# A hybrid decoder layer: how the expert stage and the kernel's opening are begun

### What is the reference?

```python
D_MODEL, SEQ, N_EXPERTS, TOP_K, D_EXPERT = 1024, 256, 32, 4, 1024
...
    for l in range(DEPTH):                     # DEPTH = 1
        xn = rmsnorm(x, norm1_scale[l])
        x = x + hybrid_mixer(xn, w_in[l], ...)  # attention and RG-LRU, gated, then merged @ w_out
        xn = rmsnorm(x, norm2_scale[l])
        x = x + moe_ffn(xn, router_w[l], router_b[l], moe_w1[l], moe_b1[l], moe_w2[l], moe_b2[l])
    return rmsnorm(x, final_norm_scale)
...
def moe_ffn(xn, router_w, router_b, w1, b1, w2, b2):
    logits = xt @ router_w + router_b
    top_vals, top_idx = lax.top_k(logits, TOP_K)
    gates = jax.nn.softmax(top_vals, axis=-1)
    ...
    # for every expert e with its tokens tok and gates g:
    h = x_pad[tok] @ w1[e] + b1[e]             # 1024 -> 2048
    y = clamped_swiglu(h) @ w2[e] + b2[e]      # 1024 -> 1024
    acc = acc.at[tok].add(y * g[:, None])
```

### Which lines change?

- Opening: ScalarE loads its table and takes one root before it issues loads; it issues four of the eight vector loads, SyncE the other four. TensorE does 18 warming matmuls instead of 14, and transposes the first half of x ahead of the vectors.
- Mixer's end: `w_out` comes in four quarters of 1024 KB in slots of the expert ring, the high and low parts stay in the same slots, and SyncE hands each slot to an expert piece when its quarter is used.
- Routing: GpSimd makes the second half's product with the norm's scale instead of VectorE; the scale and router weights are loaded earlier; the normalized tokens are stored in another order of columns, so that the gather reads contiguous columns. Matmuls between logits and gather are reordered.
- First pair: the scatter of zeros and the writing of zeros are left out, second weights are loaded by halves and released one by one.
- All pairs: pieces of the first weights cover 512 rows of a matrix in two halves, each 16 KB contiguous per partition, instead of 256 rows whole; activations are stored in another order of columns.

`LONG_FROM` equals `LONG_TO`, so no load is longer than before, and the slots of the pieces are the same.

```diff
--- before.py
+++ after.py
...
-FIRST_SLOT_OF = [(10, 6, 8, 5, 7, 2, 0, 3, 1, 4, 9)[n % DEPTH] for n in range(EP * PAIR_CHUNKS)]
+FREED = (10, 6, 8, 5, 7, 2, 0, 3, 1, 4, 9)
+LONG_FROM, LONG_TO = EP, EP
+
+
+def first_round_pieces():
+
+    pieces = []
+    for i in range(EP):
+        if LONG_FROM <= i < LONG_TO:
+            pieces += [(i, js) for js in ((0, 2), (1, 3), (4, 6), (5, 7), (8,), (9,), (10,), (11,))]
+        else:
+            pieces += [(i, (j,)) for j in range(PAIR_CHUNKS)]
+    held = {slot: (-1, n) for n, slot in enumerate(FREED)}
+    slot_of, signal_of, fills, held_by = {}, {}, {}, []
+    count = dict.fromkeys(FREED, 0)
+    for i, js in pieces:
+        choices = [(u,) for u in range(DEPTH)] if len(js) == 1 else [(u, u + 1) for u in range(DEPTH - 1) if u != R - 1]
+        slots = min(choices, key=lambda us: (max(held[u] for u in us), min(held[u] for u in us)))
+        held_by.append([held[u] for u in slots])
+        count[slots[0]] += 1
+        for u, j in zip(slots, js):
+            held[u] = (i, j)
+            slot_of[i, j], signal_of[i, j], fills[i, j] = u, slots[0], count[slots[0]]
+    return pieces, slot_of, signal_of, fills, held_by, count
+
+
...
+        OUT_UNITS = (0, 3, 1, 4)
+        out_low = [place(f"out_low{q}", u * SLOT, [P, 2, D]) for q, u in enumerate(OUT_UNITS)]
+        out_high = [place(f"out_high{q}", u * SLOT + 2 * D, [P, 2, D]) for q, u in enumerate(OUT_UNITS)]
...
+            def rows(first, count, src):
+                sp_.dma_start(pv[first:first + count, :], src).then_inc(pv_in, 16)
+
+            rows(PV_BX, DC, rg_bx[0].rearrange("(c b) i -> c (b i)", b=2))
+            rows(PV_LAM, DC, rg_lambda[0].rearrange("(c p) -> c p", p=P))
+            rows(PV_GB, 2 * DC, gate_bias[0].rearrange("(c p) -> c p", p=P))
+            rows(PV_N2, DC, norm2_scale[0].rearrange("(c p) -> c p", p=P))
             sp_.dma_start(wf, w_in[0][:, F0:F0 + HEADS].rearrange("(k p) h -> p k h", p=P)).then_inc(wf_in, 16)
             sp_.dma_start(fb[:], f_bias.rearrange("a h -> h a")).then_inc(fb_in, 16)
...
                 if j < W1_CHUNKS:
-                    first = 2 * P * (j // 2)
+                    first = 4 * P * (j // 4)
                     sp_.dma_start(dst.rearrange("p (e n) -> p e n", e=1),
-                                  moe_w1[0, bass.ds(i * 2 + j % 2, 1), first:first + 2 * P, :]
-                                  .rearrange("e (p k) n -> p e (k n)", k=2)).then_inc(slot_full[s], 16)
+                                  moe_w1[0, bass.ds(i * 2 + j % 2, 1), first:first + 4 * P, :]
+                                  .rearrange("e (p h k) n -> p e h (k n)", h=2, k=2)[:, :, j // 2 % 2, :]) \
+                       .then_inc(slot_full[s], 16)
...
+                first_round_pair = isinstance(g, int) and g == 0
                 if j < W1_CHUNKS - 2:
-                    if isinstance(g, int) and g == 0:
+                    if first_round_pair:
                         sp_.wait_ge(w1_used, j + 1 if j < FINE_TO else FINE_TO // 2 + (j // 2 + 1))
                     else:
                         sp_.wait_ge(w1_used, g * (W1_CHUNKS // 2 - 1) + (FINE_TO // 2 + j // 2 + 1))
                 elif j < W1_CHUNKS:
                     sp_.wait_ge(hidden_full, g * 4 + 4)
+                elif first_round_pair and j < PAIR_CHUNKS - 1:
+                    sp_.wait_ge(w2_used, j - W1_CHUNKS + 1)
                 elif j < PAIR_CHUNKS - 2:
-                    sp_.wait_ge(w2_used, g + 1)
+                    sp_.wait_ge(w2_used, g + 3)
                 else:
                     sp_.wait_ge(y_full, g * 2 + 2)
...
+                for g, old in HELD_BY[n]:
+                    if g >= 0:
+                        wait_used(g, old)
+                if len(js) == 2:
+                    load_long(s, j, i)
+                elif (i == 0 and (j < FINE_TO or j >= W1_CHUNKS)) or (i == EP - 1 and j >= FINE_FROM):
+                    load_fine(s, j, i)
                 else:
-                    load(FIRST_SLOT_OF[n], j, i)
+                    load(s, j, i)
...
-                sp_.dma_start(chunk(n).rearrange("p k n -> p (k n)").rearrange("p (k n) -> p k n", k=4),
-                              w_out[0][j * NB:(j + 1) * NB, :].rearrange("(k p) n -> p k n", p=P)) \
-                   .then_inc(slot_full[n % RAW], 16)
-                if j == 0:
-                    wait_mix_chunk_used(sp_, CH_AP + 1)
-                    next_expert_load(5)
+            def load_out(q):
+                sp_.dma_start(ring[:, OUT_UNITS[q], 0:2 * D].rearrange("p (k n) -> p k n", k=2),
+                              w_out[0][q * 2 * P:(q + 1) * 2 * P, :].rearrange("(k p) n -> p k n", p=P)) \
+                   .then_inc(out_in[q], 16)
+
+            wait_mix_chunk_used(sp_, CH_AP + 1)
+            load_out(0)
+            next_expert_load(5)
+            wait_mix_chunk_used(sp_, CH_RP)
+            load_out(1)
+            load_out(2)
             wait_mix_chunk_used(sp_, CH_RP + 1)
+            load_out(3)
             next_expert_load(6)
-            wait_mix_chunk_used(sp_, CH_O)
-            next_expert_load(8)
-            wait_mix_chunk_used(sp_, CH_O + 1)
-            next_expert_load(EP * PAIR_CHUNKS)
+            for q, until in ((0, 7), (1, 8), (2, 9), (3, len(PIECES))):
+                if q < 3:
+                    sp_.wait_ge(out_used, q + 1)
+                else:
+                    b, before_ = use(U_O + 3)
+                    sp_.wait_ge(full[b], before_ + 1)
+                next_expert_load(until)
...
+            pool.wait_ge(bias_rows_ready, 4)
+            pool.wait_ge(norms_in, 16)
+            for h in range(2):
+                b, before_ = use(U_O + 2 + h)
+                pool.wait_ge(free[b], before_ + 1)
+                c = slice(h * NB, (h + 1) * NB)
+                pl.tensor_tensor(product[:, c], xs[:, 1, c], n2b[:, c], ALU.mult).then_inc(product_ready, 1)
...
-            for n in range(14):
+            for n in range(18):
                 mm(bank[7][:, :], ones[:], ones[:, 0:1].to_broadcast([P, NB]), start=True, stop=True)
             pe.wait_ge(ident_ready, 1)
-            pe.wait_ge(pv_in, 16 * 8)
-            tr(bank[5][:, 0:PV_ROWS], pv[:, :], ident[0:PV_ROWS, 0:PV_ROWS]).then_inc(pv_full, 1)
...
+                if t == 0:
+                    pe.wait_ge(pv_in, 16 * 8)
+                    tr(bank[5][:, 0:PV_ROWS], pv[:, :], ident[0:PV_ROWS, 0:PV_ROWS]).then_inc(pv_full, 1)
...
+            def out_rows(q, n):
+
+                t, half = n // 2, n % 2
+                b, before_ = use(U_O + n)
+                if q == 0:
+                    pe.wait_ge(free[b], before_)
+                if n == 0:
+                    pe.wait_ge(merged_ready, q + 1)
+                    split(2 * CH_O + q)
+                for j in range(2):
+                    k = 2 * q + j
+                    cols = slice(half * NB, (half + 1) * NB)
+                    last = mm3(bank[b][:, :], (mergedH[:, k, t * P:(t + 1) * P], mergedL[:, k, t * P:(t + 1) * P]),
+                               (out_high[q][:, j, cols], out_low[q][:, j, cols]), start=(k == 0), stop=(k == DC - 1))
+                if q == 3:
+                    last.then_inc(full[b], 1)
+                elif n == 3:
+                    last.then_inc(out_used, 1)
+
+            for q in range(2):
                 for n in range(4):
...
+                    out_rows(q, n)
+            for n in range(2):
+                for q in (2, 3):
+                    out_rows(q, n)
+            out_rows(2, 2)
+            transposed2(0, 0)
+            out_rows(2, 3)
+            transposed2(0, 1)
+            out_rows(3, 2)
+            out_rows(3, 3)
...
             pe.wait_ge(rw_ready, 1)
             logits(0, 0)
             logits(0, 1)
+            transposed2(1, 0)
             transposed2(1, 1)
-            pe.wait_ge(bias_ready, 1)
-            pe.wait_ge(bias_rows_ready, 4)
-            first_biases((0, 1))
             logits(1, 0)
             pe.wait_ge(consts_ready, 6)
             pe.wait_ge(mask_ready, 1)
             mm(bank[7][:, 0:E], before[:], mask[:, 0, :], start=True, stop=True).then_inc(pos0_full, 1)
             logits(1, 1)
-            pe.wait_ge(pos0_read, 1)
-            mm(bank[7][:, E:2 * E], ones[:], mask[:, 0, :], start=True, stop=False)
-
-            def gather_tokens(t):
-
-                for j in range(2):
+            pe.wait_ge(bias_ready, 1)
+            pe.wait_ge(bias_rows_ready, 4)
...
                     gather(r * EP + 1)
                 else:
+                    pe.wait_ge(first_sel, 1)
+                    gather_tokens(0, halves=(0,))
                     first_biases((2,))
-                    pe.wait_ge(first_sel, 1)
-                    gather_tokens(0)
                     pe.wait_ge(mask_ready, 2)
+                    mm(bank[7][:, E:2 * E], ones[:], mask[:, 0, :], start=True, stop=False)
                     mm(bank[7][:, E:2 * E], before[:], mask[:, 1, :], start=False, stop=True)
```

(149 more changed lines are left out.)

45 lines of the change are left out of this document (14 added, 31 removed).

### Where does the old version spend its time?

How to read it: one execution, slowest core, us unless ns; L and a number is a source line. 1 busy time by engine, 2 the same in 40 slices (tenths; PEclk the granted TensorE clock), 3 DMA queues, 4 the chain that set the end, 5 groups by cost and what they waited for, 6 DMA issues and landing times.

```text
span 1208.0 us, 14573 instructions
## 1 busy us (share of the span) xinstructions
PE 1130.1 (94%) x6038; PEld 602.7 (50%) x6038; DVE 392.3 (32%) x679; ACT 272.0 (23%) x459; POOL 77.7 (6%) x71
## 2 busy tenths in 40 slices
PE   8999999999999999998988989989898989798997
PEld 6998999996434344343434343434343434243432
DVE  5997765655221222111111111111111212121212
ACT  6566666333101021010101010101010202020102
POOL 2000014200000000000000000000000000000000
PEclk9999999999999999999999999999999999999999
DMA  8646355779999999999999999999999999999995
GB/s 265 210 140 251 112 196 212 288 266 387 427 419 426 426 426 427 428 426 429 426 429 426 426 427 428 425 426 428 426 428 427 428 427 426 427 428 426 428 421 204
DMA packets 55903, 449.86 MB, mean 372 GB/s; under 512 B 8192, under 2 KB 10336, under 8 KB 29984
## 3 DMA queue, kind: packets, MB, share of 16 engines
q1 hardware_dynamic: 54048, 447.69, 89.8%
q10 hardware_dynamic: 1792, 1.25, 0.4%
HBM read 447.87 MB, written 1.05 MB: 372 GB/s over the span
## 4 chain that ended last, share of the span: by engine, by line
issue 78%; PE 16%; POOL 3%; ACT 1%; DVE 1%; DMA 0%; ACTq 0%; POOLq 0%; DVEq 0%
PE bank L668 4%; PE bank L670 4%; PE bank L669 4%; POOL arena L651 2%; PE bank L1052 1%; PE bank L739 1%; PE bank L781 0%; PE bank L791 0%; DMA arena<-in_norm_scale 0%; PE bank L803 0%; POOL xnL L610 0%; PE bank L776 0%; ACTq L1115 0%; ACT high_w L1145 0%; POOL recL L633 0%
## 5 line engine op out<-in xcount | busy, mean ns | idle before, releaser
L993 PE MATMUL bank<-ring,arena 128*64 128x512 f32 x1184 | 354.5, 608 | 33.3 <-DMA ring<-in_moe_w 22.6
L993 PE MATMUL bank<-arena 128*64 128x512 f32 x864 | 282.1, 609 | 25.3 <-DMA arena<-in_moe_w 13.9
L993 PEld LDWEIGHTS bank<-ring,arena 128*64 128x64 f32 x1184 | 112.0, 140 | 194.9 <-issue 194.9
L993 PEld LDWEIGHTS bank<-arena 128*64 128x64 f32 x864 | 88.8, 140 | 147.8 <-issue 147.4
L1052 PE MATMUL bank<-arena 128*64 128x512 f32 x560 | 161.8, 597 | 0.0
L1052 PE MATMUL bank<-ring,arena 128*64 128x512 f32 x464 | 140.4, 597 | 0.0
L1361 ACT ACTIVATE arena<-arena 128x512 f32<-128x512 f32 x32 | 20.2, 630 | 523.7 <-DVE arena L1810 523.7
L1832 DVE SCALAR_TENSOR_TENSOR yL<-bank,slot_gate,yH 128x512 fp32r<-128x512 f32 x31 | 23.3, 750 | 288.6 <-ACT yH L1376 288.6
L668 PE MATMUL bank<-xnH,high_w 128*128 128x256 f32 x384 | 111.5, 290 | 0.6 <-DVE low_w L1462 0.4
L669 PE MATMUL bank<-xnL,high_w 128*128 128x256 f32 x384 | 108.6, 283 | 0.0
L670 PE MATMUL bank<-xnH,low_w 128*128 128x256 f32 x384 | 108.6, 283 | 0.0
(11 more groups left out here) (252 smaller groups left out, 1096.6 us busy)
## 6 DMA issues: line engine op xcount, KB each, us to landing
ring<-in_moe_w SPq DMA_DIRECT2D x103, 2048.0 KB, 40.6
arena<-in_moe_w SPq DMA_DIRECT2D x89, 2048.0 KB, 40.6
ring<-in_w_in SPq DMA_DIRECT2D x13, 2048.0 KB, 7.9
ring<-in_w_attn_proj SPq DMA_DIRECT2D x2, 2048.0 KB, 8.6
ring<-in_w_rec_proj SPq DMA_DIRECT2D x2, 2048.0 KB, 7.9
ring<-in_w_out SPq DMA_DIRECT2D x2, 2048.0 KB, 10.8
arena<-in_x SPq DMA_DIRECT2D x2, 512.0 KB, 4.5
ring<-in_w_in SPq DMA_DIRECT2D x2, 512.0 KB, 7.1
```

What stands on the lines that cost most here:

```text
L993: last = mm(H[b][s, :], xgT[:, k, s], w[e][:, b * NB:(b + 1) * NB], start=False, stop=(k == W1_CHUNKS - 1))
```

### What were the times without the change?

| what | before |
|---|---|
| median of 3 runs | 1208.83 us (1208.53 to 1208.88) |
| the profiled execution: its time, its span | 1209.76 us, 1208.0 us |
| TensorE busy | 1130.1 us, 94% |
| VectorE, ScalarE, GpSimd busy | 392.3, 272.0, 77.7 us |
| read from HBM | 447.87 MB |
| expert weight loads (into `ring` and `arena`) | 103 + 89 of 2048.0 KB |

### What was expected?

Bound by the expert weight stream: the first pair's releases come about 3 us earlier, the queue has up to 4 us, the smaller sets the end; with shorter gaps 3 to 4 us, giving 1205.2 us, between 1202.5 and 1207.8 us.

### Faster or slower?

Run time stayed within half a per cent, up by 0.21%.

The changed kernel takes 1212.51 us (median of 12 runs, 1211.73 to 1213.91) against 1209.09 us of the kernel before (12 runs, 1208.53 to 1211.48). The ratio is 1.0021, 95% interval 1.0013 to 1.0029: slower by 1.6 to 3.5 us. The medians stand 3.4 us apart, the ratio makes it 2.5 us, and the spans of the two profiled executions 2.2 us. The prediction was 1205.2 us, faster. The profiled execution took 1211.88 us, with a span of 1210.2 us (before 1208.0 us).

What follows compares the result with a forecast made beforehand.

Steps and rivals of the forecast that it cites:

- What bounds the kernel: Expert stage: bound by the weight stream at 428 GB/s; its end moves with the moment from which the queue never runs dry.
- More weights before the routing: Output weights in quarters let pieces go from about 255.8 us; queue full from about 276 instead of 279.6 us, over 3 us.
- The routing about 1 us earlier: Routing before the first pair: token choice no longer behind two VectorE products, 0.69 us each; about 1 us earlier.
- The opening about 1 us: Kernel start, where TensorE waits 2.69 us for the vectors: the new opening was to bring the first pair about 1 us forward.
- The empty scatter about 1 us: First expert pair: leaving out its scatter of zeros, 0.50 us and its three followers, was to save about 1 us.
- Finer release of the second weights: First expert pair: releasing second weights more finely was to remove the last late release; no separate size given.
- The way to the other side: First-weight pieces lower the stream's rate by 0.8%, some 900 us grow by 7 us, about 1212 us; slower given 0.06.

### Why was the prediction wrong?

The main cause: in the changed kernel the first expert pair starts 4.15 us later (293.88 us against 289.73 us), no slot is freed in the meantime, and the weight queue is dry from about 293 to 298 us (7 GB/s against 433 GB/s). The pair starts late for two reasons: VectorE adds the fourth output block 2.45 us later, as it scales tokens first, and TensorE's clock falls to its lower level in the routing. What the change saves behind that start is 2.0 us: from the start of the first pair to the end the kernel takes 916.3 us instead of 918.3 us. Worked out, 4.15 - 2.0 gives 2.2 us, the difference of the two spans (2.5 us by the ratio of all runs). In seven versions of the changed kernel that remainder was 915.8 to 916.5 us, whatever the start. So the start sets the end.

- **What bounds the kernel** was right: the stream of expert weights at 427 GB/s, and its end moves with the moments in which the queue is dry. The condition was stated too, that releases in the first pair must keep up.
- **More weights before the routing**: right. Pieces were foreseen at 255.8, 261.5, 267.3 and 276 us, and were issued at 255.6, 261.8, 267.3 and 276.6 us. That last one, the ninth, came 3 us earlier than before, and from 250 to 270 us the kernel moves 294 instead of 220 GB/s. It gained nothing by itself, since the queue then held fewer pieces to bridge the routing with: both kernels hold 11 slots, and the twelfth piece must wait for the first pair. One reading was off without a part in the sum: in the kernel before the two pieces behind the one at 255.75 us went 10.9 and 11.3 us later, and 11.7 us is the length of their row.
- **The routing about 1 us earlier**: this is the step that failed, in its sign: the first pair came 4.15 us later, with the opening's gain already in it. It counted that the token choice no longer stands behind two products on VectorE. It did not count where the fourth output block is added. The quarters made the third block late (277.80 us against 274.89 us), and the two scaling operations behind it in VectorE's program then stood in front of the fourth block, with 3.05 us. With the scaling put ahead of the third block's addition the kernel took 1209.86 us, ratio 0.9996 (0.9987 to 1.0005), where the changed one has 1.0021 (1.0013 to 1.0029). With TensorE finishing the third block first it took 1209.41 us, ratio 0.9994 (0.9985 to 1.0003). Even then nothing of the forecast 1 us was seen: in that trace, with the clock up, the first pair started at 289.87 us against 289.73 us. The matmul on the first token choice did come 0.39 us earlier (282.71 us against 283.10 us), but the last logits came 0.45 us later (283.58 us against 283.13 us). They waited for ScalarE's copy of the last transposes, which stood behind a root that waits for VectorE's mean square, and the mean square now stood behind the token choice. This is read from the traces; no run put the mean square back.
- **The clock was not in the sum at all.** TensorE waited 1.0, 0.7 and 0.8 us in the routing, where it had one wait of 0.8 us and one of 0.45 us before, as the fourth block came late and the bias matmuls that had stood there were moved behind the logits. No run moved the bias matmuls back alone. The granted clock then stood at 0.50 from 284 to 290 us, the 1.2 GHz level, against 1.00 before. With ten matmuls on constants in these gaps and nothing else changed, the clock stayed at 1.00, the first pair started 2.20 us earlier and the kernel took 1209.56 us, ratio 0.9996 (0.9987 to 1.0005). That is about half of the 4.15 us; the other 1.95 us (291.68 us against 289.73 us) remain with the order. The Trainium skill, "TensorE: Matmul & The Clock Gate", section "What's actually happening", says that the lower clock is the default state and activity is what releases it; by that rule idle gaps cost more than their length, and the trace agrees, 0.84 us on eight logits matmuls alone (1.92 us against 1.08 us).
- **The opening about 1 us**: TensorE's first mixer matmul came 0.97 us earlier (15.65 us against 16.62 us), but the slot release that lets the first quarter of the output weights go came only 0.54 us earlier (232.17 us against 232.71 us). Both differ as much between executions: in the six traces with the new opening that matmul came at 15.65 to 17.50 us and the release at 232.17 to 232.69 us. With the old opening put back into the changed kernel they came at 15.42 and 232.58 us, and the kernel took 1212.26 us, ratio 1.0015 (1.0006 to 1.0024). So a gain of 1 us was not there, and none could be shown in the time.
- **The empty scatter about 1 us**: under-sized. The kernel before scattered zeros twice, four matmuls each time, after the second and after the third group; one of the two was counted. They took 1.13 us each (296.75 to 297.88 us and 301.46 to 302.59 us), 2.3 us together. From the start of the first pair to the release after its sixth group it took 24.4 us before (289.73 to 314.14 us) and 21.9 us after (293.88 to 315.73 us), 2.6 us less, so the scatters are nearly all of it.
- **Finer release of the second weights**: right. After the sixth group four more pieces were issued within 15.6 us instead of 20.1 us, and from 316 to 340 us the kernel moved 426 instead of 411 GB/s. By these rows that is worth some 0.8 us of the stream (an estimate).
- **The way to the other side**, that the new pieces slow the stream, did not happen: 427 GB/s from 530 to 1180 us in both. With the old pieces and column order put back the kernel took 1211.17 us, ratio 1.0007 (0.9997 to 1.0016).

With the third block first and the gaps filled the kernel took 1208.74 us, ratio 0.9987 (0.9978 to 0.9996): the first version that is clear of the kernel before, and still only 0.13% faster.

### What carries over to other kernels?

When a stage in front of a saturated queue is made to free buffers earlier, ask at once when the next buffer after those comes free: here eleven slots were filled sooner, and the twelfth piece still waited for the first use of them. If blocks of a computation are reordered, go through every engine that takes them in program order: work that fitted into a wait before can now stand in front of the block that the chain needs. When a reordering opens gaps on TensorE, look at the granted clock behind them: here ten matmuls on constants in three gaps of 0.7 to 1.0 us kept it up and brought the next stage 2.20 us forward. Where it would have stayed up anyway they cost 0.84 us.

### What did the runs show of the hardware?

The clock falls at short gaps, and not in every execution. Two versions did the same matmuls around 280 to 284 us, with waits of 0.25 and 0.70 us in one and 0.25 and 0.69 us in the other; in the profiled execution of the first (scaling ahead of the third block's addition) the clock went to 0.50, and the first pair started at 292.65 us, in that of the other (third block finished first) it stayed at 1.00, with 289.87 us. The second one's runs spread over 3.9 us (1207.74 to 1211.66 us); with the gaps filled over 1.0 us. Whether the clock makes that spread is open: the kernel before, whose trace shows no fall in the routing, spread over 3.8 us in the 33 runs beside it. In the opening the clock differed too. In six traces with the same opening it was granted at 0.62 to 1.00 from 13 to 17 us, and the first mixer matmul came at 15.65 to 17.50 us.

GpSimd and VectorE hold each other up. In the changed kernel GpSimd's first product took 2.00 us while VectorE scaled, and its second, on the same size, 1.27 us with VectorE mostly in other work:

```profile
278.67 2.00 POOL L703 TENSOR_TENSOR arena<-arena 128x512 f32<-128x512 f32 x1 [59.40 <-DVE arena L1728]
282.18 1.27 POOL L703 TENSOR_TENSOR arena<-arena 128x512 f32<-128x512 f32 x1 [1.51 <-DVE arena L1728]
```

VectorE's two scaling operations took 1.14 and 2.08 us there, and 1.15 us each when they ran ahead of the product. Beside the second product VectorE's cast of 128x8 took 0.54 us, and 0.17 us without a product beside it. The Trainium skill, "SBUF — State Buffer", section "SBUF: two separate sides", says that a VectorE operation with two inputs in that memory and a GpSimd operation that reads it exclude each other for the whole instruction; the trace agrees with it: the product ran 0.73 us longer, and the second scaling 0.94 us.

Writing in the new column order (neighbours 512 bytes apart) made these operations slower without any overlap: VectorE's activation step took 1.06 us instead of 0.69 us (0.69 us again with the old column order put back), ScalarE's scaling 1.15 us instead of 0.71 us, each on 128x512. In return the transposes read their tokens side by side, and their weight loads took 141 ns instead of 209 ns.
